# Order of the first loads, place of the first tanh, and the last row tile in three pieces, in a decoder layer on eight cores

**Profile.** One profiled execution on the slowest core, in us unless ns is written; L12 is line 12 of the kernel. 1 busy time (PEld: TensorE's weight loads), 2 busy tenths in 40 slices (PEclk: granted clock), 3 DMA queues, 4 the chain that ended last, 5 costly groups with the idle time before them and its releaser, 6 DMA issues.

```text
span 803.9 us, 15076 instructions; the slowest of 8 cores (799.4 to 803.9 us)
## 1 busy us (share of the span) xinstructions
PE 770.4 (96%) x4994; PEld 400.9 (50%) x4994; DVE 557.8 (69%) x627; ACT 412.4 (51%) x648; POOL 211.4 (26%) x278
## 2 busy tenths in 40 slices
PE   5799999999999999999999999999999999999995
PEld 2566555556565644444445444445444444444442
DVE  4457557867797877789999999999899805333222
ACT  5447487696855576565645555555556303111111
POOL 5003101202141311354444434434444400000000
PEclk9899999999999999999999999999999999999998
DMA  8988955552696773131221311311312453523211
GB/s 202 176 176 156 179 144 147 120 197 62 145 205 177 160 184 135 34 59 32 44 47 31 55 35 30 59 32 34 54 29 38 99 157 124 192 105 113 96 53 53
DMA packets 40179, 83.81 MB, mean 104 GB/s; under 512 B 10115, under 2 KB 22915, under 8 KB 39958
## 3 DMA queue, kind: packets, MB, share of 16 engines
q1 hardware_dynamic: 32756, 55.42, 23.9%
q0 software_dynamic: 7056, 27.27, 20.5%
q10 hardware_dynamic: 290, 0.15, 0.1%
HBM read 80.90 MB, written 19.71 MB: 125 GB/s over the span
## 4 chain that ended last, share of the span: by engine, by line
PE 84%; DMA 4%; issue 3%; ACT 3%; DVE 3%; SPq 2%; POOL 0%; DVEq 0%; ACTq 0%; POOLq 0%
PE ps L1083 35%; PE ps L1291 20%; PE ps L665 14%; PE ps L828 6%; DMA arena<-xp 3%; PE ps L715 3%; ACT arena L499 3%; PE ps L1123 3%; DVE arena L503 2%; SPq L487 2%; PE ps L642 1%; DMA arena<-arena 1%; DVE arena L515 1%; DVE arena L508 1%; PE ps L737 0%
## 5 line engine op out<-in xcount | busy, mean ns | idle before, releaser
L1083 PE MATMUL ps<-arena 128*128 128x512 bf16 x1408 | 308.5, 378 | 0.8 <-ACT arena L499 0.3
L499 ACT ACTIVATE arena<-arena 128x168 f32<-128x168 f32 (+7 forms) x219 | 153.9, 709 | 235.2 <-DVE arena L508 133.8
L503 DVE SCALAR_TENSOR_TENSOR arena<-ps,arena 128x1020 f32<-128x1020 f32 (+2 forms) x200 | 234.5, 1191 | 17.4 <-ACT arena L499 8.9
L1083 PEld LDWEIGHTS ps<-arena 128*128 128x128 bf16 x1408 | 135.0, 97 | 163.3 <-issue 1.6
L503 DVE SCALAR_TENSOR_TENSOR arena<-arena 128x168 f32<-128x168 f32 (+10 forms) x217 | 187.7, 874 | 32.8 <-POOL arena L782 14.3
L665 PE MATMUL ps<-arena 128*128 128x384 bf16 (+1 forms) x960 | 160.2, 325 | 7.9 <-ACT arena L499 6.2
L1291 PE MATMUL ps<-arena 128*128 128x512 bf16 x748 | 161.6, 379 | 0.0
L508 POOL TENSOR_TENSOR arena<-arena 128x1020 bf16<-128x1020 f32 (+2 forms) x88 | 118.1, 1343 | 112.8 <-DVE arena L503 86.8
L499 ACT ACTIVATE arena<-ps,arena 128x1020 f32<-128x1020 f32 (+2 forms) x112 | 109.6, 987 | 51.1 <-PE ps L1083 50.6
L508 DVE TENSOR_TENSOR arena<-ps,arena 128x512 f32<-128x512 f32 (+4 forms) x98 | 60.9, 623 | 103.1 <-PE ps L1291 86.8
L665 PEld LDWEIGHTS ps<-arena 128*128 128x128 bf16 x960 | 93.2, 100 | 66.2 <-issue 12.9
(11 more groups left out here) (41 smaller groups left out, 223.0 us busy)
## 6 DMA issues: line engine op xcount, KB each, us to landing
arena<-xp SPq DMA_DIRECT2D x29, 512.0 KB, 6.4
arena<-wup POOLq DMA_DIRECT2D x22, 512.0 KB, 6.5
x2d<-arena SPq DMA_DIRECT2D x17, 512.0 KB, 4.2
arena<-x2d SPq DMA_DIRECT2D x17, 512.0 KB, 5.6
yp<-arena SPq DMA_DIRECT2D x16, 512.0 KB, 2.7
arena<-arena SPq DMA_DIRECT2D x64, 97.8 KB, 3.5
arena<-wdn POOLq DMA_DIRECT2D x11, 512.0 KB, 6.1
arena<-winb POOLq DMA_DIRECT2D x4, 768.0 KB, 26.7
```

Of the source, the lines that this page charges most:

```text
L499: P.add("act", lambda e: e.activation(out=out, in_=in_, func=func, **kw), reads=reads, writes=writes, c=c - 60.0, table=TABLES.get(func), ...
L503: P.add("dve", lambda e: e.scalar_tensor_tensor(out=out, in0=in0, scalar=scalar, in1=in1, op0=op0, op1=op1), reads=reads, writes=writes, c ...
L1083: ins = e.matmul(ps[:, b, :], lhsT=wv[:, k, 128 * gv:128 * gv + 128], rhs=h2T[:, k, c0:c0 + 512], start=(k == 0), stop=(k == 7))
```

**Timings so far.**

| | before |
|---|---|
| time, median of 3 runs | 807.36 us (806.93 to 808.4) |
| time of the profiled execution | 805.48 us |
| its span, slowest core | 803.9 us |
| TensorE (PE) busy | 770.4 us, 96% |
| VectorE (DVE) busy | 557.8 us, 69% |
| ScalarE (ACT) busy | 412.4 us, 51% |
| share of PE in the chain that ended last | 84% |
| mean DMA rate over the span | 104 GB/s |

**Reference program.**

```python
h = _rmsnorm(x, norm_mix_g)
proj = jnp.einsum('ntd,dc->ntc', h, w_in)
a_val, a_gate, b_gate, c_gate, b_in = jnp.split(proj, ...)
u = a_val * jax.nn.sigmoid(a_gate)
ua, nbuf_a = _causal_dwconv(u, buf_a, w_conv_a)                      # width 31
ya = jax.nn.silu(_head_layernorm(ua + b_conv_a, gn_a_g, gn_a_b)) * beta_a
z = c_gate * b_in
zb, nbuf_b = _causal_dwconv(z, buf_b, w_conv_b)                      # width 3
yb = b_gate * zb * beta_b
x = x + jnp.einsum('ntc,cd->ntd', jnp.concatenate([ya, yb], axis=-1), w_out)
h = _rmsnorm(x, norm_ffn_g)
up = jnp.einsum('ntd,df->ntf', h, w_up)
upc, nbuf_f = _causal_dwconv(up, buf_f, w_conv_f)                    # width 3
gate, val = jnp.split(upc, 2, axis=-1)
x = x + jnp.einsum('ntf,fd->ntd', jax.nn.silu(gate) * val, w_down)
...
y = _rmsnorm(x, norm_final_g)
```

**Modification.** The tiles of chunk 1 are loaded through GpSimd's queue, between `wA0` and `wA1`, and all these loads wait for `xn1` alone. The squares and the root of chunk 1 are recorded ahead of the projections of chunk 0, and the first tanh waits for that root. The last row tile of the down projection is computed in pieces of 512, 256 and 256 columns, each added, squared and multiplied by the norm's weights by itself; its last scaling is shared by ScalarE and VectorE, and it is stored in two halves through two queues.

```diff
--- before.py
+++ after.py
@@ -492,11 +492,11 @@
 
     TABLES = {AF.Silu: "silu", AF.Tanh: "silu", AF.Sqrt: "sqrt"}
 
-    def act(out, in_, func, reads, writes, name="act", **kw):
+    def act(out, in_, func, reads, writes, name="act", after=(), **kw):
         c = 190.0 + 0.833 * fsz(in_)
         c += 93.0 * sum(1 for k in ("scale", "bias") if k in kw and not isinstance(kw[k], float))
         c += 190.0 if "accum_out" in kw else 0.0
-        P.add("act", lambda e: e.activation(out=out, in_=in_, func=func, **kw), reads=reads, writes=writes,
+        P.add("act", lambda e: e.activation(out=out, in_=in_, func=func, **kw), reads=reads, writes=writes, after=after,
               c=c - 60.0, table=TABLES.get(func), name=name)
 
     def dve_stt(out, in0, scalar, in1, op0, op1, reads, writes, name="stt"):
@@ -550,7 +550,6 @@
             dma(eng, ap[0:nt, :], x_src(kind, row, nt), writes=[key], pool=f"{key}_{eng}", n=1, after=after)
 
     load_xn(0)
-    load_xn(1, early=True, after=["xn1"])
     for (i_, ch) in enumerate(CHUNKS):
         for t in range(len(ch[2])):
             P.over[f"h2_{i_}_{t}"] = ["xe0", "xe1", "xe2"]
@@ -558,7 +557,9 @@
     dma("act", prm, prm_in, writes=["prm"], pool="c")
     dma("act", wc_s, wc4, writes=["wc_s"], pool="c")
     for c in range(4):
-        dma("pool", wA[c].rearrange("p k n -> p (k n)"), wina[c], writes=[f"wA{c}"], pool="wa", n=4, after=["xn0" if c == 0 else "xn2"])
+        dma("pool", wA[c].rearrange("p k n -> p (k n)"), wina[c], writes=[f"wA{c}"], pool="wa", n=4, after=["xn1"])
+        if c == 0:
+            load_xn(1, eng="pool", early=True, after=["xn1"])
 
 
     memset("dve", epsv, EPS, ["eps"])
@@ -574,7 +575,7 @@
                                                      base=-32 * s, pattern=[[-1, 32]], channel_multiplier=1),
               writes=["i32s"])
     for c in range(3):
-        dma("pool", wB[c].rearrange("p k n -> p (k n)"), winb[c], writes=[f"wB{c}"], pool="wb", n=4, after=["xn2"])
+        dma("pool", wB[c].rearrange("p k n -> p (k n)"), winb[c], writes=[f"wB{c}"], pool="wb", n=4, after=["xn1"])
     cp("dve", ident_b, ident_f, ["ident_f"], ["ident_b"])
     memset("dve", ones1, 1.0, ["ones1"])
     for hf in range(2):
@@ -675,7 +676,7 @@
         P.add("pe", mm8(bg, n, wA[c], 0, i), reads=[f"wA{c}"] + hk, writes=[f"ps{bg}"], c=8 * (n / 2.4 + 9), name=f"A{i}{c}g")
         P.add("pe", mm8(bv, n, wA[c], 128, i), reads=[f"wA{c}"] + hk, writes=[f"ps{bv}"], c=8 * (n / 2.4 + 9), name=f"A{i}{c}v")
         t = next_tmp()
-        act(tmp[t][:, 0:n], psb(bg, n), AF.Tanh, [f"ps{bg}"], [f"tmp{t}"], scale=0.5)
+        act(tmp[t][:, 0:n], psb(bg, n), AF.Tanh, [f"ps{bg}"], [f"tmp{t}"], scale=0.5, after=["st1_2"] if (i, c) == (0, 0) else ())
         dve_stt(ub[p][:, c, 30:30 + n], tmp[t][:, 0:n], 1.0, psb(bv, n), ALU.add, ALU.mult,
                 [f"tmp{t}", f"ps{bv}"], [f"ub{p}_{c}"])
         if i == NCH - 1:
@@ -863,13 +864,13 @@
     load_xn(2, eng="pool", after=["wA0"])
     dma("pool", wB[3].rearrange("p k n -> p (k n)"), winb[3], writes=["wB3"], pool="wb", n=4, after=["wA0"])
     setup_rest()
+    for t in range(3):
+        sq1(1, t)
+    root(st1, 0, 3, "st1")
     for c in range(4):
         stA(0, c)
     halo(0)
     setup_cb()
-    for t in range(3):
-        sq1(1, t)
-    root(st1, 0, 3, "st1")
     for t in range(3):
         hn1(1, t)
         T1(1, t)
@@ -1298,7 +1299,45 @@
     for n in range(NLEAD):
         for hf in range(2):
             down_mm(n, hf, 0, KLEAD)
+    def last_tile(n):
+        kind, row = tiles3[n]
+        s = n % NX2
+        col = row + (SEQ if kind == "s" else 0)
+        bq = [banks3[n], banks3[n] + 1, pair_slot()]
+        spans = [(0, 512), (512, 256), (768, 256)]
+        dst = ys if kind == "s" else yp[row:row + 128, :]
+        for q, (c0, w) in enumerate(spans):
+            pv = ps[:, bq[q], 0:w]
+
+            def f(e, pv=pv, c0=c0, w=w):
+                ins = None
+                for k in range(NJ):
+                    wt = wd_slice(k, c0 // 512)[0][:, c0 % 512:c0 % 512 + w]
+                    ins = e.matmul(pv, lhsT=actT[:, k, col:col + 128], rhs=wt, start=(k == 0), stop=(k == NJ - 1))
+                return ins
+            wk = sorted({wd_slice(k, 0)[1] for k in range(NJ)})
+            P.add("pe", f, reads=wk + [f"at{k}" for k in range(NJ)], writes=[f"ps{bq[q]}"], c=NJ * w / 2.37, name=f"D{n}.{q}")
+            xa = x2[s][:, c0:c0 + w]
+            tt("dve", xa, pv, xa, ALU.add, [f"ps{bq[q]}", f"x2_{s}"], [f"xq{q}"])
+            act(hn3[:, c0:c0 + w], xa, AF.Square, [f"xq{q}", "st3"], ["junk3", f"st3_{3 + q}"], accum_out=st3[:, 3 + q:4 + q])
+            if q == 0:
+                P.add("dve", lambda e: e.tensor_scalar(out=st3[:, 6:7], in0=st3[:, 3:4], scalar1=1.0 / D, scalar2=EPS, op0=ALU.mult, op1=ALU.add),
+                      reads=["st3_3"], writes=["st3_6"], c=150.0, name="part")
+            if q == 1:
+                dve_stt(st3[:, 6:7], st3[:, 4:5], 1.0 / D, st3[:, 6:7], ALU.mult, ALU.add, ["st3_4", "st3_6"], ["st3_6"])
+            tt("dve", xa, xa, gb3[:, c0:c0 + w], ALU.mult, [f"xq{q}", "gb3"], [f"xq{q}"])
+        act(st3[:, 5:6], st3[:, 5:6], AF.Sqrt, ["st3_5", "st3_6"], ["st3_5"], scale=1.0 / D, bias=st3[:, 6:7])
+        recip(st3[:, 5:6], ["st3_5"])
+        act(x2[s][:, 0:512], x2[s][:, 0:512], AF.Copy, ["xq0", "st3_5"], ["xq0"], scale=st3[:, 5:6])
+        dma("act", dst[:, 0:512], x2[s][:, 0:512], reads=["xq0"], pool="yl", n=1)
+        P.add("dve", lambda e: e.tensor_scalar(out=x2[s][:, 512:D], in0=x2[s][:, 512:D], scalar1=st3[:, 5:6], scalar2=None, op0=ALU.mult),
+              reads=["xq1", "xq2", "st3_5"], writes=["xq1", "xq2"], c=600.0, name="fin")
+        dma("sp", dst[:, 512:D], x2[s][:, 512:D], reads=["xq1", "xq2"], pool="y", n=4)
+
     for n, (kind, row) in enumerate(tiles3):
+        if n == len(tiles3) - 1:
+            last_tile(n)
+            break
         s = n % NX2
         b0 = banks3[n]
         for hf in range(2):
```

**Predicted.** The kernel was taken as bound at the start by data arrival order and at the end by the last row tile's serial finish; 5 + 1.5 = 6.5 us gained, so 801.0 us, range 797.5 to 805.0.

**After the run.** The kernel needs nearly the same time, 0.41% less.

Over 20 runs of each kernel the changed one takes 804.99 us and the one before 808.27 us: ratio 0.9959, 95% interval 0.9949 to 0.9969, so about 3.3 us faster. Forecast were 801.0 us and 6.4 us of gain, with a range that just holds the time. The profiled execution took 804.09 us.

A forecast was written before the change was run, and what follows sets the result against it.

The forecast's parts named there:

- the order of arrival binds: At the start: DMA engines are full at 211 and 173 GB/s, so only the order of loads can be changed.
- behind the release at about 6 us: Start: one weight block and three x tiles follow, 2.5 MB with another x tile; chunk 1's last tile lands near 18 us.
- the engines stay full: Start: 2.5 MB of loads move at about 200 GB/s, so chunk 1's last tile lands some 6 us earlier.
- Won at the start, it carries through.: Between start and end: TensorE is busy almost without gaps, so time won at the start should carry through.
- The start, 5 us.: Chunk 1's last tile lands some 6 us earlier; later loads on the same full engines eat 1 us: 5 us gained.
- The end, 1.5 us.: After the last matmul: add, square and scaling fall from 0.70, 1.16 and 1.28 to 0.45, 0.6 and 0.6 us.
- One table switch goes too.: At the start: one table switch is saved as well; no size of its own was given.

**Why the prediction was right in direction and wrong in size.**

The change made the kernel 3.3 us faster (808.27 to 804.99 us, ratio 0.9959) where 6.4 us were forecast. The direction was right, and so was the account of the end. Of the start it was right that the order of arrival binds, and on half of the cores it came as forecast; on the other half it did not, and those set the time.

**Main cause.** All large loads of the start now wait for the core's own first x tile. Of each pair of neighbouring cores one gets that tile 1.1 to 2.3 us after the other; there the DMA engines run dry (share 0.01 from 9 to 10.5 us on the slowest core, 1.03 on its neighbour), and that core loses most of the gain. The two cores of a pair end 6.5 us apart in the median, 2.7 us in the kernel before, and the time is that of the slower. With the same queue, loads and TensorE list, but all loads released by the 64 KB of learned rows, the distance was 2.65 us and the kernel took 800.91 us, ratio 0.9928 (0.9913 to 0.9944), against 0.9959 (0.9949 to 0.9969): about 2.5 us of the missing gain come back through the release alone, and the time forecast, 801.0 us, is reached. With the first weight block alone put back to its old release, by the learned rows, the distance was 1.5 us (802.51 us, ratio 0.9940, 0.9919 to 0.9961), although chunk 1's tiles were still released by the first x tile: it is the hole in front of the first block that splits the pairs.

**The failed step: "behind the release at about 6 us".** From it the prediction had chunk 1's last tile in near 18 us. The release came at 6.2 to 6.9 us on four cores and at 8.0 to 8.6 us on the other four, and the tile was squared at 16.9 to 17.8 us and at 20.9 to 21.7 us. On the four early cores the forecast came true, and the dense stream of projections, forecast near 28 us, starts at 27.2 to 28.2. But the time is the maximum of eight cores, and the prediction read one: in the trace of the kernel before, too, the first x tile is squared at about 6 us on one core of each pair and at 7.3 to 8.6 us on the other. It also took for granted that the engines stay full, which the rows of the kernel before showed only for a kernel in which the first weight block was already under way when the tile came. So the term of 5 us for the start was sized for half of the cores; without the new last tile the start gave 1 us.

**"Won at the start, it carries through."** On the cores with the early tile it does, and it is about the 5 us forecast; on the late ones next to nothing was won. The first transposes of chunk 1 start 7.0 us earlier in the mean on the early cores (27.6 to 20.6) and 3.4 us on the late ones (28.2 to 24.8, mean of the early or late cores of either kernel), but that flatters: 16 matmuls of chunk 0's projections, 2.0 us, now stand behind these transposes and no longer ahead. A fair point is the end of the input projections ahead of chunk 1's first convolution, with the same work done in both kernels but for eight matmuls of the output projection (1.89 us), which are subtracted here: it comes at 86.2 us instead of 90.9 on the early cores, 4.6 us sooner, and at 91.2 instead of 91.3 on the late ones. The early cores keep it: they end 2.0 to 8.5 us sooner than the same cores before, 6.2 in the mean, of which some 1.5 belong to the last tile. The late ones are 1.1 us behind by 211 us (210.4 and 211.5 us), where a convolution begins behind which both kernels take the same time but for the last tile. The idle time of TensorE in front of the transposes is no new loss: 5.20 us on the slowest core, 5.18 on the same core before, and a lower clock behind it in both. New is what happens at chunk 1's first convolution. On the slowest core it waited 3.12 us for the rows that the DMA engines shift between partitions, and its 64 matmuls took 4.47 us (granted clock 0.66 from 94 to 99 us), where the neighbour waited 0.89 us and took 2.81 us. In the kernel before the same core waited 1.81 us and also took 2.81.

**What the prediction left out: the new order makes that convolution wait.** With the squares, root and tanh of chunk 1 moved, TensorE's list has the first convolution of chunk 1 directly behind the input projections, and the eight matmuls that stood between them come later. In the five kernels with the new order it waits 2.1 to 2.4 us in the mean of the cores, and its matmuls take over 4 us, not 2.8, on 22 of 40 cores; with the old order it is 0.1 to 1.1 us and 2 of 24. By itself the new order gave no time (ratio 1.0008). What the early release would give with the old order was not run.

**The start, 5 us.** Measured by itself, without the new last tile: ratio 0.9988 (0.9975 to 1.0000), 1 us of time, although the mean core gained 2.8 us.

**The end, 1.5 us.** The chain from the last matmul to the last scaling shrank by 1.55 us. By itself the new last tile gave 2.3 us (ratio 0.9971, 1.3 to 3.4 us), so the term was right within its interval, and it is the larger part of the measured gain.

**"One table switch goes too."** The move that saves it (squares, root and tanh) gave ratio 1.0008 (0.9994 to 1.0022) alone: no gain, for the reason above.

**What stays open.** That a pair's two cores get in each other's way at the first loads is read from the statistics (74 of 76 pairs differ by over 2 us, against 37 of 76 for cores paired otherwise); no run took a neighbour's loads away. The Trainium skill (HBM Reference, Specifications (TRN2)) says that the two cores of a pair share the bandwidth of one HBM domain. That the split runs within the pairs agrees with it; which of the two comes first, and why, no run shows. With all loads released early the slowest core ends 3.7 us before that of the kernel with the new last tile alone (799.3 and 803.0 us), not 5: in its trace the first convolution of chunk 1 still waits 3.77 us for the shifted rows and takes 4.47 us. Why the lower clock comes behind that wait on some cores and not on others was not taken apart.

**What to carry to other kernels.**

A train of loads should be released by something small and early that comes at the same time on every core, not by the first large transfer, which came 1 to 2 us later on one core of each pair: the hole that opens behind a late one is paid by the slowest core, and that one sets the time. On several cores, read a start from all cores, and look at the distance between neighbours as well as at the mean; a change can move the mean by 3 us and the time by 1. A short idle time in front of TensorE can cost twice, once as the wait (3.12 us) and once as the lower clock behind it (4.47 us of matmuls instead of 2.81). And a new order is to be judged by every wait that it uncovers: here it brought the first transposes of chunk 1 forward and made the first convolution wait.

**What the runs showed of the hardware.**

- The halves of a pair split in almost every run, with the sides changing: within pairs the median distance was 6.5 us in the changed kernel and 2.7 us before.
- Loads that convert 32 bit numbers to 16 bit ones filled the DMA engines at 150 to 180 GB/s (share 1.01 and 154 GB/s from 20 to 25 us on core 4), while in a stretch with x tiles, which are not converted, it was up to 399 GB/s (share 1.02, 12 to 15 us on that core). The profile counts the bytes written: a weight block is 512 KB in it and 1 MB of 32 bit numbers in memory, so some 300 to 360 GB/s were read, by estimate. A full DMA share says little about the rate shown beside it.
- From the start of the first issue on GpSimd's queue to that queue's first packet it took 1.4 us on each of the four early cores and 2.2 to 2.9 us on the four late ones (core 5: issue at 8.60, first packet at 11.19 us, 1 GB/s from 9 to 10.5). The Trainium skill (DMA: Bandwidth & Descriptors, Specifications) gives about 1 us to the first byte on that path; here it was more, and over twice that on the late cores.
